# A two-layer decoder trunk on eight cores: 44 products of TensorE with unread results taken out

### What does this kernel compute?

```python
D_MODEL, SEQ, DEPTH, N_HEADS, D_FF, PLE_DIM = 1024, 512, 2, 8, 2816, 256
def reference(x, p, ...):
    h = x
    for i in range(DEPTH):
        hn = rmsnorm(h, mix_norm_g[i])
        if i % N_MIXERS == 0:
            mix = diff_attention(hn, ...)      # layer 0
        else:
            mix = multiscale_pool(hn, ...)     # layer 1: causal means over 2, 4, 8, 16 tokens, then w_pool
        h = h + mix
        h = h + conv_glu_ffn(rmsnorm(h, ffn_norm_g[i]), w_up[i], conv_w[i], conv_b[i], w_down[i])
        gate = jax.nn.sigmoid(rmsnorm(h, ple_norm_g[i]) @ w_ple_gate[i])
        h = h + gate * (p[i] @ w_ple_proj[i])
    return rmsnorm(h, final_norm_g)
```

### What was edited?

The helper and its seven calls are taken out; nothing else is different. With the call goes its wait for the weight unit that it read; the same unit is waited for again by the product that uses it.

```diff
-            def keep_warm(unit, to, count):
-                pe.wait_ge(*ready(unit))
-                for _ in range(count):
-                    pe.matmul(bank[to][0:OWN, :], ps[:, 0, 0:OWN], high(unit)[:, 0:512], start=True, stop=True)
...
             embedding(0, T0, 1)
-            keep_warm(wo, 0, 6)
             turn_weights(HEADS - 2)
...
             outputs(HEADS - 2)
-            keep_warm(wo + 1, 5, 4)
             turn_weights(HEADS - 1)
...
             ffn(0)
-            keep_warm(FIRST["gate0"], 2, 3)
             turn_residual("ple0", 0)
-            keep_warm(FIRST["gate0"], 2, 8)
             rows_product("ple0", FIRST["gate0"], (0, 1), COLUMNS_FIRST, {0: {1: lambda: turn_residual("ple0", 1)}})
...
             turn_residual("ffn1", 0)
-            keep_warm(FIRST["up1.0"], 5, 10)
             ffn(1)
-            keep_warm(FIRST["gate1"], 2, 3)
             turn_residual("ple1", 0)
-            keep_warm(FIRST["gate1"], 2, 10)
             rows_product("ple1", FIRST["gate1"], (0, 1), COLUMNS_FIRST, {0: {1: lambda: turn_residual("ple1", 1)}})
```

### Where does the old version spend its time?

One profiled execution on the slowest core, in us unless ns is written; L12 is line 12 of the kernel. 1 busy time (PEld: TensorE's weight loads), 2 busy tenths in 40 slices (PEclk: granted clock), 3 DMA queues, 4 the chain that ended last, 5 costly groups with the idle time before them and its releaser, 6 DMA issues.

```text
span 446.3 us, 5842 instructions; the slowest of 8 cores (439.7 to 446.3 us)
## 1 busy us (share of the span) xinstructions
PE 392.7 (88%) x1706; PEld 254.7 (57%) x1706; DVE 317.0 (71%) x473; ACT 272.5 (61%) x398; POOL 37.1 (8%) x55
## 2 busy tenths in 40 slices
PE   2849999999999987898999999796989999999590
PEld 2737876767776654554655656464644556565360
DVE  1527939557566756679879889875677969888954
ACT  3457628342532563678777795674748887877643
POOL 0058000000000110220000000014100000000000
PEclk9969999999999998898999999998889999999996
DMA  6999628622020944999999999967369999995001
GB/s 149 280 350 327 238 94 271 200 95 94 1 95 1 317 167 176 289 344 309 313 327 341 349 345 344 365 253 272 117 195 298 297 332 347 341 344 204 0 0 24
DMA packets 16358, 102.73 MB, mean 230 GB/s; under 512 B 2094, under 2 KB 2434, under 8 KB 4486
## 3 DMA queue, kind: packets, MB, share of 16 engines
q1 hardware_dynamic: 16104, 101.21, 67.8%
q0 software_dynamic: 224, 1.16, 1.0%
HBM read 101.84 MB, written 0.26 MB: 229 GB/s over the span
## 4 chain that ended last, share of the span: by engine, by line
PE 65%; DVE 13%; issue 9%; ACT 6%; DMA 3%; SPq 2%; POOL 0%; DVEq 0%; ACTq 0%; POOLq 0%
PE bank L1004 21%; PE bank L1001 8%; DVE w_lo L688 7%; PE bank L1241 7%; PE bank L1147 3%; PE bank L1149 3%; PE bank L1148 3%; DMA w_raw<-weights 3%; PE bank L1042 3%; PE bank L1043 3%; PE bank L1044 3%; ACT w_hi L450 2%; PE bank L1098 1%; PE bank L1029 1%; PE bank L1097 1%
## 5 line engine op out<-in xcount | busy, mean ns | idle before, releaser
L688 DVE TENSOR_TENSOR w_lo<-w_raw,w_hi 128x2048 fp32r<-128x2048 f32 x80 | 181.4, 2286 | 20.4 <-ACT w_hi L450 20.1
L450 ACT ACTIVATE w_hi<-w_raw 128x2048 fp32r<-128x2048 f32 x80 | 151.7, 1907 | 4.0 <-DMA w_raw<-weights 3.7
L1004 PE MATMUL bank<-w_hi,xs 128*84 128x512 f32 (+2 forms) x368 | 131.6, 413 | 6.4 <-DVE w_lo L688 4.6
L1004 PEld LDWEIGHTS bank<-w_hi,xs 128*84 128x84 f32 (+2 forms) x368 | 56.5, 153 | 40.3 <-issue 15.0
L1004 PE MATMUL bank<-w_lo,xs 128*84 128x512 f32 (+2 forms) x192 | 78.0, 406 | 0.0
L1241 PE MATMUL bank<-w_hi,gs 128*84 128x512 f32 (+1 forms) x132 | 50.3, 423 | 4.2 <-DVE gs L900 3.7
L1001 PE MATMUL bank<-w_raw,x 128*66 128x512 f32 (+1 forms) x96 | 43.8, 599 | 0.0
L1042 PE MATMUL bank<-w_hi,x_hi 128*128 128x512 f32 x64 | 26.8, 419 | 15.6 <-DVE w_lo L718 8.0
L1004 PEld LDWEIGHTS bank<-w_lo,xs 128*84 128x84 f32 (+2 forms) x192 | 29.8, 155 | 13.7 <-issue 2.1
L1241 PE MATMUL bank<-w_lo,gs 128*84 128x512 f32 (+1 forms) x88 | 34.6, 394 | 0.0
L612 ACT ACTIVATE u_sb<-bank,small 84x512 f32<-84x512 f32 (+1 forms) x22 | 15.1, 684 | 30.2 <-PE bank L1004 18.1
(11 more groups left out here) (149 smaller groups left out, 510.2 us busy)
## 6 DMA issues: line engine op xcount, KB each, us to landing
w_raw<-weights SPq DMA_DIRECT2D x92, 1024.0 KB, 9.2
x_raw<-xT SPq DMA_DIRECT2D x8, 256.0 KB, 7.6
w_raw<-weights SPq DMA_DIRECT2D x4, 256.0 KB, 7.9
rows_sb<-rows POOLq DMA_DIRECT2D x1, 792.0 KB, 12.7
h<-x_own SPq DMA_DIRECT2D x1, 336.0 KB
x<-xqT SPq DMA_DIRECT2D x1, 336.0 KB, 14.9
h<-h POOLq DMA_DIRECT2D x1, 256.0 KB, 4.1
out<-emb SPq DMA_DIRECT2D x2, 128.0 KB, 2.4
```

Of the source, the lines that this page charges most:

```text
L450: act.activation(high(m)[:, :], raw(m)[:, :], ACT.Copy).then_inc(hi_done, 1)
L688: dve.tensor_tensor(low(m)[:, :], raw(m)[:, :], high(m)[:, :].bitcast(F32), ALU.subtract).then_inc(lo_done, 1)
L1004: last = pe.matmul(dst, xs[:, k, x_at], part(unit)[:, kk * 512:(kk + 1) * 512], start=k == 0 and i == 0, stop=k == KT - 1 and i == len(way ...
```

### How long did it take before?

| what | before |
|---|---|
| median of 3 runs | 447.84 us (447.52 to 478.29) |
| the profiled execution's own time | 448.06 us |
| its span on the slowest core | 446.3 us (the eight cores: 439.7 to 446.3) |
| granted TensorE clock, mean of each core | 0.956 to 0.972 of full speed |
| TensorE busy (matmul) | 392.7 us, 88%, 1706 instructions |
| VectorE busy | 317.0 us, 71% |
| ScalarE busy | 272.5 us, 61% |
| VectorE low part of a unit, L688, x80 | 181.4 us, mean 2286 ns |
| ScalarE high part of a unit, L450, x80 | 151.7 us, mean 1907 ns |
| TensorE share of the chain that ended last | 65% |

### What was predicted before the run?

TensorE was not taken to set the pace where the change acts: it waits for VectorE's residual sum. Three half-clock spells, 4 to 5 us, less 2.1 us gained, gave about 2.4 us net: 450.2 us, between 446.4 and 454.5.

### Did it help?

The kernel needs nearly the same time, 0.43% more.

| what | before | after |
|---|---|---|
| median in this comparison | 448.51 us (9 runs) | 450.66 us (449.93 to 451.24, 9 runs) |
| ratio of after to before | 1 | 1.0043, 95% interval 1.0027 to 1.006 |
| the profiled execution's own time | 448.06 us | 450.66 us |
| its span on the slowest core | 446.3 us | 449.1 us |
| granted TensorE clock, mean of each core | 0.956 to 0.972 | 0.937 to 0.951 |

The change costs 0.43%, about 2 us. Forecast were 450.2 us and a range of 446.4 to 454.5. In some executions, whatever the kernel, the cores of one die are granted less clock and take some per cent longer; they are left out of the ratios (here one run of before, at 478.29 us).

What follows compares the result with a forecast made beforehand.

Steps and rivals of the forecast that it cites:

- 2.1 us of gain: Both gate stages together: products start sooner without fillers, 1.8 us at the last and 0.3 us at the first.
- 4 to 5 of loss: Half clock on real products of each gate stage and the FFN after the pooling: about 4 to 5 us more.
- Five of seven calls end before what the next instruction waits for: Five of the seven filler calls only fill a wait, so removing them gives nothing.
- 0.3 us gained at the first gate stage: First gate stage: the eight fillers end at 289.38 us, the path without them near 289.1, so 0.3 us.
- 1.8 us gained at the last gate stage: Last gate stage: ten fillers end at 425.85 us, VectorE's path at 424.0, so products start about 1.8 us sooner.
- Three spells of half clock, 4 to 5 us: One spell of about 4 us at each gate stage and the FFN after the pooling, 4 to 5 us in all.
- the price: Each spell costs up to 2 us; at a gate unit eight products take about 4 us against VectorE's 2.29.

### Why was the prediction right, and which of its terms were not?

**The main cause.** The loss is 2.26 us in the first gate stage (the `gate0` products, right behind the first FFN), where products of TensorE that pace the stage now run at half clock. The stage takes 12.82 us on the mean core for 10.56; two cores have 3.4 us of half clock in it and six 6.0 to 6.8, where none had any. With only that stage's eleven fillers put back it took 10.57 again and the kernel was at 0.9973 of before. The forecast of 450.2 us (measured 450.66) had the mechanism right, small gains of an earlier start set against half clock on real products. That it came so close is luck: every term that it did not put at zero was off, and the errors cancelled. Both sides were put too high, 2.1 us of gain and 4 to 5 of loss.

**Five of seven calls end before what the next instruction waits for: right.** On all eight cores the 18.40 us that hold both attention calls have the same length without them, and attention's end with the first FFN takes 112.25 and 112.32 us on the mean core. But a call that delays nothing can still hold the clock: with only the eight fillers behind the first gate stage's transposes in, and not the three ahead of them, four of eight cores had 2.6 to 3.3 us of half clock in the stage.

**0.3 us gained at the first gate stage: nothing was.** The first product starts 2.43 us after the transposes start with and without the fillers. The estimate took 0.44 us for the gain and the low part; at this stage's 84 rows they take 0.51 us, and the eight fillers ended just as the low part did.

**1.8 us gained at the last gate stage: 1.24 at the start of the products, 0.4 at the instruction that sets the end.** The products start 3.04 us after the transposes and not 4.28 (core 3). VectorE's gain of the second half, from which on the stage runs in 10.2 us, starts 0.44 us sooner. At full clock it starts sooner still: with ten fillers moved ahead of the transposes and four left behind them the stage took 14.35 us on core 3 in place of 15.74, and the kernel was at 0.9964. On the mean core the early start is thus worth 1.2 us when the clock holds; the removal itself brought 0.16 (15.54 to 15.38), since half clock took the rest.

**Three spells of half clock, 4 to 5 us: all three came; the first cost 2.26 us, the second about 1.0, the third nothing net.** The step that failed is the price, about the same for each spell and up to 2 us.

- At the first gate stage it cost more: on six cores the half clock lasted twice as long as on the two others. There a unit is 12 products, not the 8 that the prediction used for both gate stages. At 0.23 us from start to start that is 2.8 us, more than the 2.29 of VectorE's low part, so TensorE paces the stage at full clock already (busy 10.48 of 10.58 us on core 3 before) and what the clock takes shows at 0.4 us for each us of half clock.
- At the last gate stage a unit is 8 products, 1.9 us at full clock and 3.4 at half (the prediction said about 4; ten fillers took 4.1). Half clock rose there from 3.4 us, most of it on the fillers, to between 6.7 and 9.5. It cost 0.9 us on core 3 in the hand-off, where VectorE waits for transposes and a few products, and 0.0 to 0.5 behind it, where TensorE has slack. The early start paid for it, so that the stage got no longer.
- Behind the pooling, from VectorE's scaling of its second half to the third block of the second FFN, half clock rose from 2.0 to 4.0 us on the mean core, and the stretch took 25.96 us for 26.11. Before, three cores without half clock in it took 25.15 us and five with 3.2 us took 26.5 to 26.8; after, all eight with 3.6 to 6.8 us took 25.7 to 26.1. So the spell falls elsewhere and costs less there, about 0.8 us for 1.6. The pooling itself is 0.1 us shorter: three cores before and two after had 10 us of half clock in it and took 20 us, the others had 6.7 and took 18.7. Which instructions under the spell make the difference was not tried.

**That products and not waits carry the loss of the first gate stage** was shown by cutting its products to a third: without fillers it then had up to 10.2 us of half clock and was only 0.52 us longer than with them. The pooling behind it then lost 2 us on most cores, as it had more half clock, so a spell that is cheap in one stage may be paid in the next.

The Trainium skill, in "TensorE: Matmul & The Clock Gate", Part 1, calls half rate the gate's default, which activity releases. The runs agree in direction: with eleven products of which nothing is read, and no other fillers, the first gate stage was granted 1.00, and without them 0.75 on core 3. The same page says to budget 13/16 of full speed for sustained dense matmuls on all cores. Here the measurement decides otherwise: with all eight cores at work, the stretch 288.06 to 298.64 us on core 3 before was granted 1.00 with TensorE busy 10.48 of 10.58 us. The level does occur: in the execution of the kernel with moved fillers that took 460.96 us, core 0 was granted 0.81 from 222 to 234 us.

### What carries over to other kernels?

A filler product is worth what the real products behind it would lose at half clock, less what it delays. Two parts of that loss are to be priced apart. Behind the hand-off it depends on who paces the stage: compare the products of one unit at full clock with the other engine's time for it. With 2.8 us against 2.29 each us of half clock cost 0.4 us, and eleven fillers were worth 2.3 us; with 1.9 against 2.29, 3.5 to 5.0 us of half clock cost 0.0 to 0.7. In the hand-off itself, where the other engine waits for a few short products, half clock is paid even in a stage that TensorE does not pace: 0.9 us at the last gate stage.

Place fillers in the part of the wait that has slack, and count their length at half clock, since they may meet it themselves. At the last gate stage thirteen, ten of them behind the transposes, were worth nothing (15.54 us with them, 15.38 without); fourteen, ten of them ahead of the transposes, brought six cores of eight to 14.35.

### What did the runs show of the hardware that was not expected?

Spells of half clock did not fall alike on cores that run the same program. With only the eight fillers behind the first gate stage's transposes in, four cores of one execution had none in the first gate stage and four had 2.6 to 3.3 us; at the last gate stage of the kernel before one core in eight had none, and was 1.4 us shorter in that stage. One core's profile is thus a poor witness for such a change, and the eight together a good one.

A transpose of four tiles took 0.43 us at full clock and 0.66 at half, a product 0.23 us from start to start and 0.43. So a chain that is handed from VectorE to TensorE and back feels the clock even where TensorE is idle half of the time: in the hand-off of the last gate stage on core 3 after, TensorE was busy 2.6 of 5.1 us, and it took 0.9 us more than at full clock.

Where a spell falls counts as much as its length: behind the pooling, 3.2 us of half clock cost 1.6 us before, and 3.6 us cost 0.8 after.
